# Delta stage of an eight-core block kernel: expansion, solve, turns and recurrence placed four slots later in the written order

## The chip, the cores and the metric

The kernel runs on all eight cores of one Trainium2 chip. Each core computes 128 of the 1024 tokens of the output and reads all tokens up to its own. The metric is the device time of the slowest core in microseconds (us). The engines are PE (TensorE, with PEld for its weight loads), DVE (VectorE), ACT (ScalarE), POOL (GpSimd) and SP (SyncE, which here issues all DMAs). Each engine works through its own list of instructions in order; semaphores join the lists.

## The reference, cut to what matters

The block has a modulated norm, one wide input projection, a sparse attention branch, a gated delta-rule branch of 8 heads, and a gated merge. The change lies in the delta branch. For each head, in chunks (the kernel uses 8 chunks of 128 tokens):

```
a_mat = strictly_lower((beta k) k^T * gamma)                  # one 128x128 system per chunk
sol   = triangular_solve(a_mat + I, [v beta, k beta exp(decay)])
for n in chunks:                                              # the recurrence
    v_new = u_n - w_n S;  o = qg_n S + attn_n v_new
    S     = S exp(dl_n) + kd_n^T v_new
```

Ahead of it q, k and v are projected from the normed input, convolved over 4 tokens and passed through silu.

## The kernel before, in words

`program` runs four phases: front, attention, delta, merge. `phase_delta` is written as a list of slots, 0 to 269. A slot is no length of time: every engine's block loops over the slots and issues what belongs to each, so a slot only fixes the order on each engine. Head h begins at slot 24h (`SLOTS = 24`); u is the slot counted from there. PE goes two slots at a time.

On PE a pair of slots begins with the head's projections (`project`, L113 to L115: three fp16 products for each piece of 128 rows, 12 matmuls in a pair): K in u 0 to 7, V in 8 to 15, nothing in 16 to 19, Q in 20 to 23 with only 132 columns. For heads 0 to 3 slots 14 to 21 also hold another projection (`fill`, L1712, fp32), which ACT evicts at u = 22 (L1321) before K of the next head may use that bank. For heads 4 to 7 there is no such work. Then come the recurrence steps of up to two heads (`recur`), then the head's other work.

What a head goes through, with its u before the change:

- K is convolved on DVE (L1340, u 8 to 10), passed through silu on ACT, and multiplied with itself on PE (`products`, L1569, u 12). DVE takes lengths and scales (L1352, L1369, u 12 and 13) and forms the system (`system`, L1385, u 14 and 15).
- SP writes the 16x16 diagonal blocks to DRAM and reads them back spread out (`diagonal`, L1109 and L1115, slot 15 of the head). POOL substitutes in them (L1156, L1158), for head 7 DVE does (`last_base`, L1434, slots 192 to 199).
- **Expansion** (`expand`, L1412 to L1419, DVE, u 31; 33 for heads 0 and 7) waits for POOL's substitution.
- **Solve**, doubling block size three times, each step on PE and back: `middle16` (L1609, u 34), x16 on DVE (L1505, u 35), `outer16` (L1618, u 36), subtraction and two block transposes on DVE (L1492, L1439, u 36), `middle32` (L1625, u 38), two copies on ACT (L1288, u 38), `outer32` (L1632, u 40), subtraction and three transposes on DVE (L1480, L1439, u 40), `middle64` (L1638, u 42), a copy on ACT (L1284, u 42), `outer64` (L1644, u 44), a subtraction on DVE (L1473, u 44).
- **Turns**: `turn_v` (L1580, u 42) with `values` on DVE (L1401, u 42 and 43), `turn_k` (L1586, u 44) with `keys` on DVE (L1362, u 44 and 45).
- **Recurrence**: 24 steps, one every two slots from u 44 (46 for odd heads), in three phases: a product on PE (L1654) and a residual on DVE (L1445); a product on PE (L1659, the first one L1667) and a copy on ACT (L1253); a product on PE (L1678) and the new state on DVE (L1454).

So head h's solve runs beside the projections of head h + 1, and its recurrence beside those of heads h + 2 and h + 3. After slot 191 nothing is left to project. There PE has the gate strips (L1687, slots 194 to 202) and gate sums (L1695, slots 200 and 206), the solve of head 7, and the recurrences of heads 5 to 7. `NORM`, `TURN` and `MEET` place the norm, the turn and the output products of heads 0 to 5, beside the recurrence of heads 6 and 7. Other work that stands in the order: the weight casts on ACT (L1269, slots 4, 12 and 20 of each 24) and their remainders, at slots 5 and 21 on DVE and at 13 on POOL (L1090).

Of the kernel before, what the change touches and what calls it, by code (L numbers as in the profile page):

```python
# [26 lines left out]
NT = T // P  # L27
OWN = NT - 1
KD = D // P
H = 8  # L30
# [24 lines left out]
EARLY = 6  # L55
# [913 lines left out]
SLOTS = 24  # L969
# [6 lines left out]
def phase_delta(nc, g):  # L976
# [6 lines left out]
    with ExitStack() as ctx:  # L983
# [51 lines left out]
        def heads(slot):  # L1035
            return [h for h in range(H) if 0 <= slot - SLOTS * h < LAST]

        def step_of(h, u):

            e = u - FIRST - 2 * (h % 2)  # L1040
            return e // 2 if e >= 0 and e % 2 == 0 and e // 2 < 3 * NT else None
# [24 lines left out]

        NORM = SLOTS * (EARLY - 1) + FIRST + 2 + 6 * NT + 4
        TURN, MEET = NORM + 8, NORM + 12
# [129 lines left out]
        def _(act):  # L1198
# [72 lines left out]
            for slot in range(END):  # L1271
# [7 lines left out]
                for h in heads(slot):  # L1279
                    u = slot - SLOTS * h  # L1280
                    if u == 42:
                        act.wait_ge(xm, 3 * h + 3)
                        act.wait_ge(tx, 3 * h + 2)
                        nc.scalar.copy(x64, short(2)[64:128]).then_inc(x_ok, 1)  # L1284
                    if u == 38:
                        act.wait_ge(xm, 3 * h + 2)
                        act.wait_ge(tx, 3 * h + 1)
                        nc.scalar.copy(x32[odd(0)], edges(0, 0, odd(0)))  # L1288
                        nc.scalar.copy(x32[odd(1)], edges(1, 0, odd(1))).then_inc(x_ok, 1)
# [34 lines left out]
        def _(dve):  # L1324
# [135 lines left out]
            for slot in range(END):  # L1460
# [7 lines left out]
                for h in heads(slot):  # L1468
                    u = slot - SLOTS * h
                    if u == 44:  # L1470
                        dve.wait_ge(tx, 3 * h + 3)
                        low = t2[0:64, h % 3, :, 64:128]
                        nc.vector.tensor_tensor(low, low, short(3)[0:64], ALU.subtract).then_inc(t_ok, 1)  # L1473
                    if u in (42, 43):
                        values(h, u - 42)
                    if u == 40:
                        dve.wait_ge(tx, 3 * h + 2)
# [8 lines left out]
                        flip_blocks(flip64, h, 0, 1, 1, 0).then_inc(flip_ok, 1)  # L1486
                    if u == 36:
                        dve.wait_ge(tx, 3 * h + 1)
# [10 lines left out]
                        flip_blocks(flip32, h, 2, 2, 2, 0).then_inc(flip_ok, 1)  # L1499
                    if u == 35:  # L1500
                        dve.wait_ge(xm, 3 * h + 1)
# [5 lines left out]
                        last.then_inc(x16_ok, 1)  # L1507
                    if u == (33 if h in (0, H - 1) else 31):
                        expand(h)
# [7 lines left out]
                    if u == 13:  # L1517
                        scales(h)
                    if u in (44, 45):
                        keys(h, u - 44)  # L1520
                    if u in (8, 9, 10):
# [18 lines left out]
        def _(pe):  # L1540
# [198 lines left out]
            for slot in range(0, END, 2):  # L1739
# [11 lines left out]
                for h in heads(slot):  # L1751
                    u = slot - SLOTS * h
                    for half in range(HALVES):
                        if u == 44:
                            turn_k(h, half)
                        if u == 42:
                            turn_v(h, half)
                        if u == 12:
                            products(h, half)
                    if u == 32:  # L1760
                        scores(h)
                    if u == 30:
                        turn_q(h)
                    if u == 44:
                        outer64(h)
                    if u == 42:
                        middle64(h)
                    if u == 40:
                        outer32(h)
                    if u == 38:  # L1770
                        middle32(h)
                    if u == 36:
                        outer16(h)
                    if u == 34:
                        middle16(h)
# [191 lines left out]
```

## Time and profile before

| | us |
|---|---|
| three runs | 686.28, 688.48, 691.12 |
| median | 688.48 |
| profiled execution | 688.3 |
| its span (core 5, the slowest) | 686.5 |
| spans of the eight cores | 674.9 to 686.5 |
| busy in the span: PE, DVE, ACT, POOL | 596.1, 412.0, 276.1, 177.1 |

The profiled execution has 1.8 us around its span. The busy time of PE is modelled: matmuls overlap, and 12 projection matmuls that each show 0.38 us follow each other within 2.6 us. The delta stage reaches from about 246 us to 652 us of the span.

### The profile page before, as it was taken

To read this page: it belongs to the slowest core of one execution; us is meant where nothing else is said; L and a number is where in the kernel's file an instruction comes from. 1 tells how busy PE (TensorE), PEld (TensorE's weight loads), DVE (VectorE), ACT (ScalarE), POOL (GpSimd) and SP (SyncE) were. 2 spreads that over 40 slices of the span, in tenths; PEclk is the share of its full clock that TensorE was granted. 3 is DMA by queue.
4 is the path that set the end of the run, shared out by engine and by line. 5 is a ranking of instruction groups with operands and counts; after the bars stand their busy time and mean duration, and the time that the engine had idled before them with its cause. 6 is when DMAs were issued, how large, how long until landed. Compare 5 with 4: busy or idle time off the path is not lost. (4 is left out here: it accounts for less than half of the span.)

```text
span 686.5 us, 11437 instructions; the slowest of 8 cores (674.9 to 686.5 us)
## 1 busy us (share of the span) xinstructions
PE 596.1 (87%) x4438; PEld 372.8 (54%) x4438; DVE 412.0 (60%) x899; ACT 276.1 (40%) x460; POOL 177.1 (26%) x273
## 2 busy tenths in 40 slices
PE   0599789899999889979898998999989899787875
PEld 0356338754678535445465565576665666556432
DVE  2456689999444016466476466684884957865222
ACT  3445423493343006342543453555443563523110
POOL 0100100372220022534823434244245341001000
PEclk9969899999999999989998999999999999989989
DMA  8989335438300250533624316225122230260350
GB/s 231 292 288 295 140 122 193 180 125 301 128 32 2 82 199 32 136 118 95 211 63 102 148 64 134 114 65 125 30 82 79 66 95 1 68 243 1 123 214 31
DMA packets 29734, 86.72 MB, mean 126 GB/s; under 512 B 11656, under 2 KB 13168, under 8 KB 23408
## 3 DMA queue, kind: packets, MB, share of 16 engines
q1 hardware_dynamic: 29680, 85.99, 39.2%
q8 instruction: 35, 0.57, 0.4%
q14 instruction: 19, 0.16, 0.1%
HBM read 84.88 MB, written 1.09 MB: 125 GB/s over the span
## 5 line engine op out<-in xcount | busy, mean ns | idle before, releaser
L113 PE MATMUL ps<-g_h_hi,g_w_hi 128*128 128x512 f16 (+2 forms) x368 | 131.8, 365 | 12.3 <-ACT g_late L1321 7.4
L115 PE MATMUL ps<-g_h_hi,g_w_lo 128*128 128x512 f16 (+2 forms) x368 | 131.9, 365 | 0.0
L114 PE MATMUL ps<-g_h_lo,g_w_hi 128*128 128x512 f16 (+2 forms) x368 | 131.9, 365 | 0.0
L113 PEld LDWEIGHTS ps<-g_h_hi,g_w_hi 128*128 128x128 f16 (+1 forms) x368 | 37.5, 102 | 46.8 <-issue 11.4
L1253 ACT ACTIVATE c_n_sb<-ps,c_s_neg 128x128 f32<-128x128 f32 x56 | 20.6, 367 | 94.4 <-PE ps L1659 84.1
L115 PEld LDWEIGHTS ps<-g_h_hi,g_w_lo 128*128 128x128 bf16 (+1 forms) x368 | 37.3, 101 | 38.3 <-issue 4.8
L1156 POOL TENSOR_TENSOR c_base<-g_late,c_base 128x120 f32<-128x120 f32 (+14 forms) x105 | 38.4, 366 | 70.4 <-DMA g_late<-diagonal_blocks 61.4
L114 PEld LDWEIGHTS ps<-g_h_lo,g_w_hi 128*128 128x128 f16 (+1 forms) x368 | 37.4, 102 | 32.1 <-issue 5.3
L1158 POOL TENSOR_TENSOR c_base<-c_base 128x120 f32<-128x120 f32 (+14 forms) x105 | 39.6, 377 | 8.2
L1445 DVE SCALAR_TENSOR_TENSOR c_r_sb<-ps,g_decays,c_vs 128x128 f32<-128x128 f32 x56 | 19.4, 347 | 35.1 <-PE ps L1654 35.0
L1090 POOL TENSOR_TENSOR g_w_lo<-g_w,g_w_hi 128x1024 bf16<-128x1024 f32 x7 | 14.9, 2128 | 92.5 <-ACT g_w_hi L1269 92.5
L1340 DVE SCALAR_TENSOR_TENSOR c_ky<-c_raw,g_cols,c_ky 128x1024 f32<-128x1024 f32 x24 | 30.7, 1280 | 13.2 <-ACT c_ky L1225 12.2
L1090 DVE TENSOR_TENSOR g_w_lo<-g_w,g_w_hi 128x1024 bf16<-128x1024 f32 x14 | 17.2, 1226 | 28.1 <-ACT g_w_hi L1269 28.1
L1340 DVE SCALAR_TENSOR_TENSOR c_vy<-c_raw,g_cols,c_vy 128x1024 f32<-128x1024 f32 x24 | 32.9, 1369 | 0.3
L1454 DVE SCALAR_TENSOR_TENSOR c_state<-c_state,g_decays,ps 128x128 f32<-128x128 f32 x48 | 16.5, 343 | 25.6 <-PE ps L1678 25.3
L1659 PE MATMUL ps<-c_r_sb,c_t 128*128 128x128 f32 x112 | 23.9, 296 | 8.8 <-DVE c_r_sb L1445 8.8
L1221 ACT COPY c_raw<-ps 128x512 f32<-128x512 f32 x32 | 18.5, 577 | 30.7 <-PE ps L115 30.5
L1712 PE MATMUL ps<-g_ring,g_h_own 128*128 128x512 f32 x64 | 30.6, 605 | 0.0
L1166 POOL TENSOR_TENSOR g_late<-g_late,g_csum 128x1024 f32<-128x1024 f32 x8 | 15.3, 1911 | 59.0 <-DMA g_late<-cumulative_sums 59.0
L1654 PE MATMUL ps<-c_state,c_ky 128*128 128x128 f32 x112 | 22.8, 286 | 6.1 <-DVE c_state L1454 6.1
L121 PE MATMUL ps<-g_late,g_const 128*8 128x128 f32 x48 | 7.2, 320 | 23.9 <-DVE g_late L445 23.9
L156 PE MATMUL ps<-g_ring,g_h_own 128*128 128x512 f32 x64 | 27.8, 592 | 0.0
(306 smaller groups left out, 1315.4 us busy)
## 6 DMA issues: line engine op xcount, KB each, us to landing
g_ring<-in_w_own SPq DMA_DIRECT2D x38, 1024.0 KB, 7.6
g_w<-in_w_kv SPq DMA_DIRECT2D x24, 512.0 KB, 9.2
a_ada<-in_w_mod SPq DMA_DIRECT2D x8, 1024.0 KB, 8.8
g_late<-diagonal_blocks SPq DMA_DIRECT2D x32, 256.0 KB
a_xt<-in_xt_dram SPq DMA_DIRECT2D x8, 512.0 KB, 11.1
g_late<-cumulative_sums SPq DMA_DIRECT2D x8, 512.0 KB, 4.3
g_w<-in_w_latent SPq DMA_DIRECT2D x1, 1024.0 KB, 14.8
b_uk<-in_uk_dram SPq DMA_DIRECT2D x1, 1024.0 KB, 8.2
```

The lines of the kernel that those rows point to most:

```text
L113: pe.matmul(out, a_hi, b_hi, start=first, stop=False)
L114: pe.matmul(out, a_hi, b_lo, start=False, stop=False)
L115: return pe.matmul(out, a_lo, b_hi, start=False, stop=last)
L156: last = nc.tensor.matmul(out, rows(half * HALF_K + k), g.ring[:, s % RING, k], start=(half == 0 and k == 0), stop=(half == 1 and k == HAL ...
L1090: ops.tensor_tensor(w_lo[:, m % 3], w32[:, m % 2], w_hi[:, m % 3], ALU.subtract).then_inc(w_ready, 1)
L1156: nc.gpsimd.tensor_tensor(part, table[:, j, :, j + 1:BASE], tc[:, :, j:j + 1].broadcast_to([P, NT, left]), ALU.mult).then_inc(sub, 1)
L1158: nc.gpsimd.tensor_tensor(tc[:, :, j + 1:BASE], tc[:, :, j + 1:BASE], part, ALU.subtract).then_inc(sub, 1)
L1253: nc.scalar.activation(n_sb[:, c], at(6 + c, 1), ACT.Copy, scale=(s_neg if i else s_pos)[:, i, h:h + 1]).then_inc(n_ok[c], 1)
L1340: nc.vector.scalar_tensor_tensor(out=y, in0=came, scalar=taps[:, tap:tap + 1], in1=y, op0=ALU.mult, op1=ALU.add).then_inc(conv, 1)
L1654: mm(at(6 + c, 0), ky[:, h % 4, tok], state[:, c], start=True, stop=True).then_inc(ks[c], 1)
L1659: last = mm(at(6 + c, 1), t2[:, h % 3, i], r_sb[:, c], start=True, stop=True)
L1712: last = mm(bank(FILL_BANK[n]), g.h_own[:, k], g.ring[:, s % RING, k % HALF_K], start=(k == 0), stop=(k == KD - 1))
```

## The change

A function `later(h)` gives 4 slots for heads 0 to 6 and 2 for head 7. Everything from the expansion on (expansion, solve, turns, values, keys, recurrence) is placed at v = u - later(h) where it was placed at u, on every engine. Scores, lengths, scales, systems, convolutions, casts, loads, diagonals and the filling projections keep their slots. `NORM`, and with it `TURN`, `MEET` and two DMA loads of weights that follow `MEET`, move by 4. The number of slots stays 270. No instruction is added or taken out.

```diff
+        def later(h):
+
+            return 4 if h + 1 < H else 2
+
         def step_of(h, u):
 
-            e = u - FIRST - 2 * (h % 2)
+            e = u - FIRST - later(h) - 2 * (h % 2)
...
-        NORM = SLOTS * (EARLY - 1) + FIRST + 2 + 6 * NT + 4
+        NORM = SLOTS * (EARLY - 1) + FIRST + later(EARLY - 1) + 2 + 6 * NT + 4
...
                     u = slot - SLOTS * h
-                    if u == 42:
+                    v = u - later(h)
+                    if v == 42:
                         act.wait_ge(xm, 3 * h + 3)
                         act.wait_ge(tx, 3 * h + 2)
                         nc.scalar.copy(x64, short(2)[64:128]).then_inc(x_ok, 1)
-                    if u == 38:
+                    if v == 38:
...
-                    if u == (33 if h in (0, H - 1) else 31):
+                    if v == (33 if h in (0, H - 1) else 31):
                         expand(h)
                     if u == (35 if h in (0, H - 1) else 34):
                         scores(h)
...
-                    if u in (44, 45):
-                        keys(h, u - 44)
+                    if v in (44, 45):
+                        keys(h, v - 44)
...
-                    if u == 36:
+                    if v == 36:
                         outer16(h)
-                    if u == 34:
+                    if v == 34:
                         middle16(h)
```

In the same way DVE's u == 44, 42, 43, 40, 36, 35 and PE's u == 44, 42, 40, 38 become v.

## Rows read from the trace of the kernel before

**Rows 1.** The page's first line.
```profile
span 686.5 us, 11437 instructions; the slowest of 8 cores (674.9 to 686.5 us)
```

**Rows 2.** Stretches: us, busy us of PE, PEld, DVE, ACT, POOL; clock; DMA share; GB/s.
```profile
424.18:449.73 25.55, 25.55 (x179) 14.63 (x179) 12.44 (x24) 12.44 (x23) 8.98 (x28) 0.93 0.39 126
449.73:466.39 16.66, 15.54 (x187) 13.10 (x184) 15.04 (x49) 7.32 (x14) 7.66 (x4) 0.90 0.25 68
466.39:491.74 25.35, 24.34 (x182) 14.11 (x179) 14.53 (x27) 11.47 (x22) 10.25 (x30) 1.00 0.33 84
491.74:509.07 17.33, 14.61 (x187) 11.77 (x184) 16.47 (x48) 8.59 (x16) 7.61 (x4) 1.00 0.26 66
509.07:534.55 25.48, 24.25 (x181) 14.16 (x179) 14.57 (x28) 11.64 (x22) 10.47 (x30) 1.00 0.29 84
534.55:551.90 17.35, 14.93 (x180) 12.50 (x177) 15.77 (x48) 8.74 (x16) 6.62 (x4) 0.90 0.24 67
551.90:577.93 26.03, 24.86 (x190) 14.78 (x188) 15.15 (x28) 11.57 (x22) 10.23 (x30) 1.00 0.23 61
577.93:593.50 15.57, 14.32 (x187) 11.67 (x183) 14.45 (x48) 6.65 (x14) 0.00 (x0) 1.00 0.06 7
593.50:609.48 15.98, 10.52 (x55) 4.96 (x58) 11.21 (x46) 6.79 (x14) 0.00 (x0) 0.79 0.73 232
```

**Rows 3.** Waits of PE in the delta stage: line, releaser, us, times, longest.
```profile
PE ps L1659 <- DVE c_r_sb L1445: 8.8, 10, 1.8
PE ps L113 <- ACT g_late L1321: 7.4, 3, 2.5
```

**Rows 4.** PE in order of time, head 5: start, us, instruction, [idle before].
```profile
466.39 0.38 PE L113 MATMUL ps<-g_h_hi,g_w_hi 128*128 128x512 f16 x1
...
468.98 0.38 PE L1678 MATMUL ps<-c_n_sb,c_kd 128*128 128x128 f32 x2
...
486.10 1.12 PE L1609 MATMUL ps<-g_late,c_a_t 64*64 64x32 f32 x32
...
490.68 1.12 PE L1618 MATMUL ps<-c_t,c_x 64*64 64x32 f32 x32 [0.32 <-DVE c_x L1505]
...
498.65 0.49 PE L1659 MATMUL ps<-c_r_sb,c_t 128*128 128x128 f32 x2 [1.21 <-DVE c_r_sb L1445]
...
505.72 1.15 PE L1586 MATMUL ps<-g_const,c_ky 128*128 128x128 f32 x7
506.80 1.14 PE L1644 MATMUL ps<-c_t,c_corner 64*64 64x64 f32 x16
```

**Rows 5.** DVE in order of time, head 5.
```profile
483.01 0.50 DVE L1412 STREAM_TRANSPOSE g_late<-c_base 128x128 f32<-128x128 f32 x2 [1.85 <-POOLq L1161]
...
491.85 0.85 DVE L1492 TENSOR_TENSOR c_t<-c_t,ps 64x256 f32<-64x256 f32 x2 [0.84 <-PE ps L1618]
492.74 0.88 DVE L1439 STREAM_TRANSPOSE c_flip<-c_t 32x256 f32<-32x256 f32 x2
...
495.69 2.12 DVE L1369 TENSOR_SCALAR c_sse<-c_ssk 128x8 f32<-128x8 f32 x1
```

**Rows 6.** POOL in order of time, the same stretch.
```profile
495.65 2.12 POOL L1090 TENSOR_TENSOR g_w_lo<-g_w,g_w_hi 128x1024 bf16<-128x1024 f32 x1 [12.75 <-ACT g_w_hi L1269]
```

**Rows 7.** ACT in order of time, end of head 1's projections.
```profile
325.48 0.37 ACT L1253 ACTIVATE c_n_sb<-ps,c_s_pos 128x128 f32<-128x128 f32 x1 [4.02 <-PE ps L1667]
325.87 1.28 ACT L1321 ACT_TABLE_LOAD   x1
327.16 0.60 ACT L1321 ACTIVATE g_late<-ps 128x512 f32<-128x512 f32 x1
```

**Rows 8.** DVE in order of time, ahead of head 7's expansion.
```profile
608.95 0.35 DVE L1454 SCALAR_TENSOR_TENSOR c_state<-c_state,g_decays,ps 128x128 f32<-128x128 f32 x1 [2.57 <-PE ps L1678]
```

**Rows 9.** PE in order of time, gate strips and gate sum after the projections.
```profile
609.29 1.06 PE L1687 MATMUL ps<-g_ring,g_sc_col 128*32 128x512 f32 x8
...
614.06 1.12 PE L1695 MATMUL ps<-g_late,g_const 128*128 128x512 f32 x2
```

More of the change, by code:

```diff
@@ L1469, in _ @@
                     u = slot - SLOTS * h
-                    if u == 44:
+                    v = u - later(h)
+                    if v == 44:
                         dve.wait_ge(tx, 3 * h + 3)
@@ L1473, in _ @@
                         nc.vector.tensor_tensor(low, low, short(3)[0:64], ALU.subtract).then_inc(t_ok, 1)
-                    if u in (42, 43):
-                        values(h, u - 42)
-                    if u == 40:
+                    if v in (42, 43):
+                        values(h, v - 42)
+                    if v == 40:
                         dve.wait_ge(tx, 3 * h + 2)
@@ L1499, in _ @@
                         flip_blocks(flip32, h, 2, 2, 2, 0).then_inc(flip_ok, 1)
-                    if u == 35:
+                    if v == 35:
                         dve.wait_ge(xm, 3 * h + 1)
@@ L1752, in _ @@
                     u = slot - SLOTS * h
+                    v = u - later(h)
                     for half in range(HALVES):
-                        if u == 44:
+                        if v == 44:
                             turn_k(h, half)
-                        if u == 42:
+                        if v == 42:
                             turn_v(h, half)
@@ L1763, in _ @@
                         turn_q(h)
-                    if u == 44:
+                    if v == 44:
                         outer64(h)
-                    if u == 42:
+                    if v == 42:
                         middle64(h)
-                    if u == 40:
+                    if v == 40:
                         outer32(h)
-                    if u == 38:
+                    if v == 38:
                         middle32(h)
-                    if u == 36:
+                    if v == 36:
                         outer16(h)
-                    if u == 34:
+                    if v == 34:
                         middle16(h)
```

## The prediction, made from the kernel before alone

> **What bounds the kernel now.** I read the page first: the span is 686.5 us [rows 1], and the profiled execution, at 688.3 us, lies 0.2 us under the median of the three runs, so a sum made against it stands for the runs too. Then I read the timeline of PE to find where each head's K projection and its K product begin, and asked for the busy times between these points [rows 2]: for each of heads 4 to 7, which have no filling projection, a stretch of projections and a light stretch. The reader is to see that PE is almost never idle in the first kind (0, 1.01, 1.23 and 1.17 us of some 25.5), and idle for 1.12, 2.72, 2.42 and 1.25 us in the second, where DVE is busy for 14.5 to 16.5 us of 15.6 to 17.4. So PE sets the time while it projects, and in the light stretch a chain between PE and DVE does. The waits of PE say the same: of the delta stage's idle time most is for DVE's residual, 8.8 us, and for ACT's eviction of a filling projection, three times about 2.5 us [rows 3]. After the last projection PE is busy for only 10.5 of 16.0 us (the last of [rows 2]).
>
> **What moves.** Before, `middle16` and `outer16` stand in front of the K product, under V's projections, and `middle32` to `outer64` fill the light stretch. Afterwards `middle16` to `middle64` all stand in the light stretch, and `turn_k` and `outer64` move behind the first 12 projection matmuls of the next head, which take 2.6 us (the first two of [rows 4]).
>
> - **Stretch of projections, heads 4 to 7.** Out go 1.12 + 1.12 us of `middle16` and `outer16`, in come 1.15 + 1.14 us of `turn_k` and `outer64` [rows 4]: nothing. The idle time should go: DVE waits 1.85 us for POOL at the expansion [rows 5], the residual queued behind it comes late, and so does x16 (PE waits 0.32 us, [rows 4]). The expansion, now behind K's convolution, finds POOL done. Gain 1.01 + 1.23 + 1.17 = 3.4 us.
> - **Heads 1 to 3.** Their light stretches hold filling projections, which cover the chain. Head 1 gives up 2.2 us of `middle16` and `outer16` beside V and gets them back in its light stretch, while `turn_k` and `outer64` leave it, 2.3 us, for head 2; each head passes them on, and the last lands after the projections, where PE idles. I take 2.2 us of gain. Against it: the eviction that PE waits for stood behind a 0.37 us copy, a table load of 1.28 us and itself, 0.60 us [rows 7]. Now the copy behind `middle64` stands ahead, bounded by the eviction of as many columns, 0.60 us: about 0.2 us more, three times. Net gain 1.6 us.
> - **Light stretch, heads 4 to 7.** Into its chain come `middle16` 1.12, x16, `outer16` 1.12, a subtraction 0.85 and two transposes 0.88 us [rows 4, 5]. x16 has the subtraction's shape, so I take 0.85. That is 4.8 us; 2.3 us leave with `turn_k` and `outer64`. Net 2.5 us, bounded below by nothing (should other work cover it) and above by 4.8 us (should what leaves have been covered already). I take 2.5, since PE is already waiting in this stretch, and add it to the cleanest row, head 7's 15.57 us, because the others hold low clocks (0.90) or a DVE operation of 2.12 us that comes back below. So 18.1 us each, 72.4 us for four, against 16.66 + 17.33 + 17.35 + 15.57 = 66.9: a loss of 5.5 us.
> - **After the projections.** Head 7's expansion stood behind the recurrence steps of slot 200; now those of slot 202 stand ahead too, with a gate strip on PE (1.06 us, [rows 9]) and DVE's two operations (0.35 us each by [rows 8]): 1.8 us. `outer16` rather than `middle32` now follows a gate sum of 1.12 us [rows 9], of which x16 covers 0.85: 0.3 us. Loss 2.0 us, rounded. The subtraction and `keys` of head 6 land on DVE here, under 2 us by the rows above; ahead of the expansion DVE is idle for 2.57 us [rows 8] and takes them there. The steps of heads 6 and 7 now fall into the same phase of a slot, and I cost that at nothing: one head's round trip hides the other's 0.35 us operation.
> - **Waits and queues.** ACT's square root for head h now waits for `values` at slot 23 of the head instead of 19, one slot before it is due; behind it stands V's silu, which nothing needs for 20 slots. On SP, `diagonal` waits for `middle16` of the head before, now at slot 14, one slot ahead of it, but only after it has written and awaited its blocks; behind it stand a weight load and the filling chunks. POOL's only moved work is the norm's gating, which follows head 5 as before. The output products still end before head 7's recurrence, and their DMAs come two slots nearer to its end, with the whole of the merge's first products still ahead of their use. All nothing; if that cover goes, the price is a wait like those of [rows 3], 1 to 2.5 us.
>
> Sum: -3.4 - 1.6 + 5.5 + 2.0 = +2.5 us on 688.3: **690.8 us**.
>
> **A rule on the side.** DVE's small operation of 2.12 us on 128 x 8 numbers [rows 5] began 0.04 us after POOL's remainder of 2.12 us [rows 6] and ended with it; an operation on 128 x 128 numbers takes 0.35 us [rows 8]. The Trainium skill ("SBUF — State Buffer", Who interferes with whom) says that the port pair shared by the two is an exclusive lock: the one that comes second is held for the whole instruction of the first. The rows agree with that. After the change DVE has 1.7 us less ahead of this operation (subtraction and transposes are gone from in front), so by the rows it comes before POOL's, and the forecast has no such wait. That is a rival below.
>
> **The rivals.**
>
> - *Faster: the chain shrinks.* DVE is nearly full in the light stretches; it sheds the 1.7 us ahead of the lengths, and `keys` and a subtraction move out behind it. If the idle time of PE there goes altogether (1.12 + 2.72 + 2.42 + 1.25 = 7.5 us) and nothing is paid for the longer chain, 688.3 - 3.4 - 1.6 + 2.0 - 7.5 = 677.8 us; if the chain merely costs nothing, 685.3. For it: the idle time is all behind DVE. Against: `middle16` to `middle32` add two round trips with only the recurrence steps between. Chance 0.25.
> - *Slower: the clock of PE.* Place: the light stretches of heads 4 to 7, now idler. Heads 4 and 7 ran 187 instructions there each, in 15.54 us of busy time at a granted 0.90 and in 14.32 at 1.00 [rows 2]: 1.2 us for each 0.10, as parts of the stretch fell from 2.4 to 1.2 GHz. Before, two of four fell to 0.90. At 0.85 in all four 7.3 us come on top, 698.1 us; it decides against the kernel from about 0.90 in all four (695.7). For it: 2.4 us of idleness in head 6 went with a fall; against: 2.7 us in head 5 did not. Chance 0.15. The Trainium skill ("TensorE: Matmul & The Clock Gate", What's actually happening) says that the low clock is the default and activity lifts it, which speaks against anything that thins PE's work out.
> - *Slower: the lock meets elsewhere.* If POOL's remainder again begins just before that DVE operation, in heads 4 to 6, DVE loses some 2 us in each chain, 5.9 us in all: 696.7 us. It needs K's silu, and with it ACT's cast ahead of POOL, to come as much earlier as DVE does. Chance 0.08.
> - *No effect.* A slot is only order; where every operand is there in time, moving it changes nothing. That would be the sum with its four terms near zero, 688.3 us, and is part of the forecast's spread.
>
> **The numbers.** The forecast has 0.52. Two runs of this kernel can be told apart by about 1%, 6.9 us, so "same" reaches from 681.6 to 695.4 us. The first rival's 0.25 lies mostly below that (0.20), the clock's 0.15 mostly above (0.13), the lock's 0.08 for 0.05. Faster 0.20, same 0.62, slower 0.18. The likeliest case alone, with the chain's term between nothing and its upper end (4 x 2.3 = 9.2 us more), spans 685.3 to 700, and I think its upper part unlikely. The range, 681 to 698 us, leaves out some 0.12 of the first rival and 0.08 above.
>
> **What would show it.** In the light stretches of heads 4 to 7: about 18 us each, idle time ahead of `outer16` and `middle32` for DVE, `outer64` right behind the next head's first projections. In the stretches of projections: no wait of DVE for POOL at the expansion, idle time of PE near zero. At head 1: about 2 us less up to the K of head 2. After the projections: head 7's expansion some 18 us behind the last projection instead of 16. Light stretches under 16 us at a granted 1.00 would refute the main loss; a granted clock under 0.90 in several would make the time what the second rival says.

## The result: slower by 2.6 per cent, and where the time went

The changed kernel took 706.81 us in the median of four runs (703.66 to 708.28); the kernel before took 686.28, 688.48 and 691.12 us. The ratio of the two is 1.026, with a 95% interval of 1.019 to 1.032. Timed a second time, on the chip of the last experiments, it was 1.032 (1.024 to 1.040). I had forecast 690.8 us, a range of 681 to 698 and 0.18 for slower: the time lies outside the range.

In many runs two neighbouring cores ran slower than the others at a lower clock, whatever the kernel, and a fourth run of the kernel before, 763.31 us, is left out as one of these. So I compare the median core over all runs of a kernel, which is good to some 3 us, and for causes, stage by stage, the median of the eight cores of its profiled execution.

First the page of the changed kernel (profiled execution 703.66 us): its span, the busy time of TensorE (PE), and the clock in 40 slices.

```profile
span 701.9 us, 11437 instructions; the slowest of 8 cores (689.1 to 701.9 us)
...
PE 613.0 (87%) x4438; PEld 388.1 (55%) x4438; DVE 419.0 (60%) x899; ACT 275.9 (39%) x460; POOL 177.7 (25%) x273
...
PEclk9879899999999999898998999989999898876978
```

The span grew by 15.4 us against [rows 1]. PE executes the same 4438 products as before and is busy for 613.0 instead of 596.1 us: 16.9 us more for the same work. Its idle time did not grow (88.9 us, 90.4 before). That is the mark of a lower clock, and slices 34 to 37 of the clock row (8, 8, 7, 6) show one place of it; the kernel before has no slice under 8 behind its first five:

```profile
PEclk9969899999999999989998999999999999989989
```

The busy times of the stages on the same core, the columns as in [rows 2]: first the light stretches of heads 4 to 7, then from the last projection to head 7's solve, that solve, the recurrence up to its end, and the merge.

```profile
core 3: us, PE busy (x) PEld busy (x) DVE busy (x) ACT busy (x) POOL busy (x), PEclk, DMA share, GB/s
451.81:471.72 19.91, 18.09 (x227) 15.04 (x227) 18.47 (x53) 8.75 (x15) 8.49 (x4) 0.83 0.34 77
495.02:513.92 18.90, 16.32 (x228) 13.63 (x227) 17.19 (x50) 8.58 (x15) 8.48 (x4) 0.91 0.29 77
537.27:557.75 20.48, 17.80 (x228) 15.02 (x227) 19.04 (x53) 8.75 (x15) 9.20 (x6) 0.83 0.35 83
581.05:597.79 16.74, 14.63 (x202) 12.29 (x200) 13.40 (x47) 6.34 (x12) 0.00 (x0) 0.80 0.06 5
597.79:618.47 20.68, 16.03 (x114) 9.03 (x113) 15.65 (x55) 9.20 (x20) 0.00 (x0) 0.92 0.65 212
618.47:635.94 17.47, 16.24 (x200) 14.13 (x200) 9.77 (x23) 3.64 (x9) 0.00 (x0) 0.71 0.13 53
635.94:666.63 30.69, 27.21 (x107) 18.41 (x106) 9.69 (x29) 7.75 (x21) 3.28 (x2) 0.82 0.19 69
666.63:701.89 35.26, 21.92 (x51) 9.58 (x50) 10.04 (x20) 3.80 (x11) 0.00 (x0) 0.79 0.34 119
```

In [rows 2] the granted clock of the light stretches was 0.90, 1.00, 0.90, 1.00. Now it is 0.83, 0.91, 0.83, 0.80, and the solve of head 7 has 0.71. Before, that solve, the recurrence and the merge had (core 5):

```profile
610.92:624.16 13.24, 11.77 (x201) 10.01 (x200) 9.21 (x23) 4.89 (x13) 1.12 (x1) 1.00 0.24 82
624.16:651.90 27.74, 22.31 (x103) 14.05 (x102) 8.93 (x27) 7.29 (x19) 2.15 (x2) 1.00 0.22 76
651.90:686.51 34.61, 21.28 (x51) 9.23 (x50) 10.04 (x20) 3.80 (x11) 0.00 (x0) 0.86 0.33 121
```

The light stretch of head 6 after the change, in steps of 3 us shows when it falls:

```profile
540.00:543.00 3.00, 3.00 (x37) 2.00 (x37) 2.02 (x14) 2.19 (x4) 1.34 (x1) 1.00 0.43 120
...
546.00:549.00 3.00, 1.76 (x46) 1.35 (x45) 2.90 (x5) 0.73 (x2) 2.23 (x2) 1.00 0.19 48
549.00:552.00 3.00, 1.88 (x32) 1.66 (x34) 2.97 (x4) 0.62 (x2) 3.00 (x2) 0.61 0.14 14
552.00:555.00 3.00, 3.00 (x33) 2.94 (x28) 2.91 (x7) 0.92 (x2) 1.12 (x1) 0.50 0.23 57
555.00:558.00 3.00, 3.00 (x27) 2.60 (x26) 2.94 (x5) 0.54 (x3) 0.89 (x3) 0.75 0.74 149
```

PE does `middle16`, `outer16` and `middle32` with a pause of 0.3 us ahead of the second and one of 1.2 us ahead of the third; behind them the clock drops to 0.50 (1.2 GHz, the lower of its two levels), and from 552 us on PE is busy without a pause, because its products take up to twice as long. In the timeline of PE in the solve of head 7 that reads so (start, duration, line):

```profile
618.47 1.12 PE L1615 MATMUL ps<-g_late,c_a_t 64*64 64x32 f32 x32 [0.37 <-DVE g_late L1420]
619.52 1.12 PE L1701 MATMUL ps<-g_late,g_const 128*128 128x512 f32 x2
...
624.08 0.69 PE L1631 MATMUL ps<-c_flip,c_a_t 32*32 32x32 f32 x32 [1.23 <-DVE c_flip L1444]
...
627.85 1.91 PE L1586 MATMUL ps<-g_const,c_vy 128*128 128x128 f32 x8
629.70 1.97 PE L1644 MATMUL ps<-c_corner,c_a_t 64*64 64x64 f32 x16
```

`middle64`, 1.97 us here, took 1.14 us of the same 16 products in the light stretch of head 6, where the clock had risen again.

By the median of eight cores (where a row holds several stages, their medians added) the terms of the sum came out so. "Low" is the time at the lower clock, twice the missing share of the granted clock times the length. The light stretch of head 7 and the row below it meet at the end of the last projection.

| stage | forecast | before, us (low) | after, us (low) | change |
|---|---|---|---|---|
| heads 1 to 3, both stretches | -1.6 | 143.1 | 142.5; second time 149.6 | -0.7; +6.5 |
| projections, heads 4 to 7 | -3.4 | 99.9 | 94.9 | -5.0 |
| light stretches, heads 4 to 7 | +5.5 | 67.9 (10.2) | 79.3 (27.3) | +11.4 |
| last projection to solve of head 7 | +1.8 | 17.7 (6.8) | 20.7 (3.4) | +3.0 |
| solve of head 7 | +0.3 | 13.2 (0) | 17.4 (10.2) | +4.2 |
| recurrence to its end | 0 | 27.7 (0) | 30.0 (8.5) | +2.3 |
| merge | 0 | 34.5 (9.8) | 35.0 (11.0) | +0.5 |
| median core, whole span | +2.5 | 681.3 (69.5) | 696.1 (102.7) | +14.8 |

33.2 us more at half clock cost PE at most half of that, 16.6 us, where it is busy throughout: enough for the whole loss.

### The profile page after: what moved, and what is told of

Its sections match the earlier page's. It is cut to its first block and busy times, and to the rows that moved or that the text cites. A ratio compares the mean times of both kernels' runs of the same rounds, so it can differ in the third digit from the quotient of the medians.

```text
span 701.9 us, 11437 instructions; the slowest of 8 cores (689.1 to 701.9 us)
## 1 busy us (share of the span) xinstructions
PE 613.0 (87%) x4438; PEld 388.1 (55%) x4438; DVE 419.0 (60%) x899; ACT 275.9 (39%) x460; POOL 177.7 (25%) x273
## 5 line engine op out<-in xcount | busy, mean ns | idle before, releaser
L113 PE MATMUL ps<-g_h_hi,g_w_hi 128*128 128x512 f16 (+2 forms) x368 | 135.2, 372 | 13.0 <-ACT g_late L1326 8.0
L114 PE MATMUL ps<-g_h_lo,g_w_hi 128*128 128x512 f16 (+2 forms) x368 | 135.2, 372 | 0.0
L115 PE MATMUL ps<-g_h_hi,g_w_lo 128*128 128x512 f16 (+2 forms) x368 | 134.3, 369 | 0.0
L113 PEld LDWEIGHTS ps<-g_h_hi,g_w_hi 128*128 128x128 f16 (+1 forms) x368 | 38.4, 104 | 48.1 <-issue 20.7
L1257 ACT ACTIVATE c_n_sb<-ps,c_s_neg 128x128 f32<-128x128 f32 x56 | 20.6, 368 | 98.4 <-PE ps L1665 82.0
L1345 DVE SCALAR_TENSOR_TENSOR c_vy<-c_raw,g_cols,c_vy 128x1024 f32<-128x1024 f32 x24 | 39.4, 1643 | 0.4
L1345 DVE SCALAR_TENSOR_TENSOR c_ky<-c_raw,g_cols,c_ky 128x1024 f32<-128x1024 f32 x24 | 30.7, 1280 | 14.6 <-ACT c_ky L1229 13.4
L1162 POOL TENSOR_TENSOR c_base<-c_base 128x120 f32<-128x120 f32 (+14 forms) x105 | 36.3, 346 | 8.2
L1170 POOL TENSOR_TENSOR g_late<-g_late,g_csum 128x1024 f32<-128x1024 f32 x8 | 15.7, 1959 | 63.8 <-DMA g_late<-cumulative_sums 63.8
L1094 DVE TENSOR_TENSOR g_w_lo<-g_w,g_w_hi 128x1024 bf16<-128x1024 f32 x14 | 18.5, 1319 | 19.2 <-ACT g_w_hi L1273 19.0
L1665 PE MATMUL ps<-c_r_sb,c_t 128*128 128x128 f32 x112 | 25.8, 321 | 4.6 <-DVE c_r_sb L1450 4.6
L1665 PEld LDWEIGHTS ps<-c_r_sb,c_t 128*128 128x128 f32 x112 | 20.9, 217 | 13.3 <-DVE c_r_sb L1450 8.0
L156 PE MATMUL ps<-g_ring,g_h_own 128*128 128x512 f32 x64 | 27.8, 592 | 0.0
L1660 PEld LDWEIGHTS ps<-c_state,c_ky 128*128 128x128 f32 x112 | 20.7, 214 | 12.5 <-DVE c_state L1459 5.3
## 6 DMA issues: line engine op xcount, KB each, us to landing
g_w<-in_w_latent SPq DMA_DIRECT2D x1, 1024.0 KB, 15.1
```

The lines of the kernel that those rows point to most:

```text
L113: pe.matmul(out, a_hi, b_hi, start=first, stop=False)
L114: pe.matmul(out, a_hi, b_lo, start=False, stop=False)
L115: return pe.matmul(out, a_lo, b_hi, start=False, stop=last)
L156: last = nc.tensor.matmul(out, rows(half * HALF_K + k), g.ring[:, s % RING, k], start=(half == 0 and k == 0), stop=(half == 1 and k == HAL ...
L1094: ops.tensor_tensor(w_lo[:, m % 3], w32[:, m % 2], w_hi[:, m % 3], ALU.subtract).then_inc(w_ready, 1)
L1162: nc.gpsimd.tensor_tensor(tc[:, :, j + 1:BASE], tc[:, :, j + 1:BASE], part, ALU.subtract).then_inc(sub, 1)
```

## The experiments

Fourteen runs, each a small edit. Their stages, in us, the time at the lower clock behind the stroke; "head 7" is from the end of the last projection to its solve:

| kernel | median core | light 4 | light 5 | light 6 | light 7 | head 7 | solve 7 | recurrence | merge |
|---|---|---|---|---|---|---|---|---|---|
| before | 681.3 | 16.7/3.4 | 17.3/1.7 | 18.8/5.1 | 15.3/0 | 17.7/6.8 | 13.2/0 | 27.7/0 | 34.5/9.8 |
| after | 698.5 | 20.8/6.8 | 20.9/6.8 | 20.9/6.8 | 16.7/6.8 | 20.7/3.4 | 17.4/10.2 | 30.0/8.5 | 35.0/11.0 |
| after_again | 700.2 | 20.8/6.8 | 21.0/6.8 | 21.0/6.8 | 16.7/6.8 | 20.8/3.4 | 17.4/10.2 | 30.5/10.2 | 35.3/12.2 |
| held | 693.3 | 20.3/1.7 | 19.3/0 | 20.8/3.4 | 15.1/0 | 21.6/6.8 | 14.8/0 | 29.5/6.8 | 35.1/12.4 |
| held_more | 697.6 | 19.9/0 | 21.2/3.4 | 21.3/3.4 | 15.5/0 | 21.9/6.8 | 15.8/0 | 29.6/6.8 | 35.0/12.5 |
| held_thin | 751.5 | 29.7/17.1 | 29.6/17.1 | 31.2/20.5 | 25.4/16.1 | 24.0/10.4 | 25.2/13.7 | 30.5/10.2 | 35.2/12.3 |
| first_step_old | 687.5 | 15.8/0 | 16.4/1.7 | 16.8/3.4 | 13.6/3.4 | 20.9/6.8 | 14.5/0 | 29.6/6.8 | 35.2/11.1 |
| only_last | 687.8 | 16.7/3.4 | 17.2/0 | 18.0/3.4 | 15.3/0 | 17.3/5.1 | 15.6/6.8 | 30.8/9.8 | 34.2/10.3 |
| phase_kept | 698.2 | 20.6/6.8 | 21.0/6.8 | 20.9/6.8 | 16.8/6.8 | 22.3/6.8 | 15.2/6.8 | 28.6/4.9 | 35.0/14.5 |
| tapered | 691.6 | 20.8/6.8 | 21.5/6.8 | 20.9/6.8 | 15.3/0 | 17.4/6.8 | 13.5/0 | 27.3/0 | 34.9/12.4 |
| gates_along | 695.5 | 20.8/6.8 | 21.1/6.8 | 20.8/6.8 | 16.7/6.8 | 20.7/10.2 | 13.8/0 | 29.4/6.8 | 34.4/9.8 |
| even_end | 695.7 | 20.7/6.8 | 20.9/6.8 | 20.5/6.8 | 18.5/6.8 | 18.9/6.8 | 13.3/0 | 28.0/0.9 | 34.4/10.0 |
| first_old_old_end | 684.0 | 15.8/1.7 | 18.1/1.7 | 20.3/6.8 | 15.3/0 | 16.7/5.1 | 13.5/0 | 27.3/0 | 34.8/9.5 |
| spread | 686.6 | 18.6/6.8 | 17.7/0 | 20.6/6.8 | 15.3/0 | 17.0/6.8 | 13.5/0 | 27.3/0 | 34.7/9.9 |
| both_undone | 683.9 | 15.7/1.7 | 17.9/6.8 | 17.7/3.4 | 13.4/0 | 17.1/6.8 | 14.8/0 | 27.8/0.3 | 35.0/12.6 |

The kernel before is in the row of its first profile; over the runs beside the experiments its median core was between 681.0 and 683.0 us.

### Is it the clock, or the waits?

**held.** In the changed kernel:

```diff
+ def hold(h, n):                 # heads 3 to 7, bank 0, idle there
+     ...                         # waits until the bank is free
+     for _ in range(n):
+         mm(bank(0), g.h_hi[:, 0, 0:P], g.h_hi[:, 0, 0:BANK], start=True, stop=True)
+ hold(h, 3)  ->  outer16(h);   hold(h, 4)  ->  middle32(h)
+ hold(h, 2)  ->  outer32(h);   hold(h, 2)  ->  middle64(h)
```

> The changed kernel with products of 128 x 512 that nothing reads, put on TensorE ahead of outer16 (3), middle32 (4), outer32 (2) and middle64 (2) of heads 3 to 7, in a bank that lies idle there; nothing else differs. They are 55 products, at most 55 x 0.22 = 12 us if none lay in idle time (0.22 us is a third of a projection row at full clock, 0.65 us per triple). Theory A (the clock: the changed kernel keeps PE at 1.2 GHz some 15 us more per core in the light stretches and behind the last projection, and PE pays half of that): the granted clock of the light stretches of heads 4 to 7 comes back from 0.82 to 0.91 to over 0.95, the stretch behind the last projection too, and the time falls below 701 us although work was added. Theory B (the chain: with five steps in the light stretch PE simply waits longer for DVE, the low clock is a by-product that costs little): the time is 707 us or more, up to 716.

Work was added and the median core fell from 698.5 to 693.3 us. The profiled run took 701.65 us (its median core 695.3), just over the 701 that I had named; the stages carry the reading. The windows of core 3: light stretches of heads 4, 5 and 7, and the solve of head 7.

```profile
441.67:460.52 18.85, 17.10 (x238) 13.07 (x237) 17.15 (x51) 8.73 (x15) 7.63 (x4) 1.00 0.25 78
483.83:502.96 19.13, 17.02 (x239) 12.93 (x237) 17.02 (x51) 8.56 (x15) 7.62 (x4) 1.00 0.31 82
...
571.58:586.69 15.11, 14.30 (x210) 10.63 (x209) 12.90 (x46) 6.34 (x12) 0.00 (x0) 1.00 0.06 7
...
608.30:623.05 14.75, 14.00 (x211) 10.82 (x211) 9.68 (x23) 3.63 (x9) 0.00 (x0) 1.00 0.17 70
```

At a granted 1.00 these take 18.9, 19.1, 15.1 and 14.8 us with 9 to 11 products more in each, against 20.8, 20.9, 16.7 and 17.4 in the changed kernel (medians). The clock is the cause of a large part, not a by-product. It did not come back everywhere: light stretch 6 and the recurrence still fell on most cores, light stretch 4 on half of them, light stretch 5 on three. The idle time of PE here is 2.1 us in the median of light stretch 5, where the changed kernel has 3.4, so 1.3 of the 2.4 us added (11 of 0.22 us) lie in former idle time and 1.1 on the path. The stretch at full clock without them would be about 18 us (an estimate from these rows), close to the 18.1 us of the forecast.

**held_more.** As held, with 3, 4, 4, 4 products, and 3 ahead of `outer64` of head 7.

> The changed kernel with more of the products that nothing reads: ahead of outer16 (3), middle32, outer32 and middle64 (4 each) of heads 3 to 7, ahead of outer64 of head 7 (3): 78 in all, 16.8 us of work at full clock. In the run with 55 of them the light stretches that held 1.00 throughout took 18.8 to 19.1 us (heads 4 to 6) instead of 20.9, the solve of head 7 14.75 instead of 17.4, but light stretch 6 still fell on six of eight cores. Theory A: with more of them fewer stretches fall; a stretch without low clock takes 19 to 19.7 us, still under 20.8. Against it: the stretches take 20.8 us or more although the clock is full, that is, the waits and not the clock set their length.

Stretches without low clock took 19.5 to 20.3 us, the 0.9 us of added products longer than in held; two of them still fell on most cores. I had said 19 to 19.7 us. Nothing is gained beyond held: what is added is now paid in full.

### Idle time, or small products?

**held_thin.** As held, but with `mm(bank(0)[0:64, 0:32], ident[0:64, 0:64], ident[0:64, 0:32])`, six times as many.

> As the run with 55 unread products of 128 x 512 in the changed kernel, at the same places and for about the same time (2.3 us a head by the 35 ns that one of outer16's takes), but small ones, 66 of 64 x 32 a head instead of 11. There the low clock in the light stretches of heads 4 to 7 came down from 6.8 us in each to 1.7, 0, 3.4 and 0, and the solve of head 7 from 10.2 to 0. Theory A1 (what matters is that PE stands idle in the light stretch): small products fill the idle time as well, the low clock goes as it did there, light stretches of 19 to 19.5 us. Theory A2 (small products lift the clock no more than idle time does): 6.8 us or more of low clock stay in each of these stretches, which then take 21 to 23 us, and the solve of head 7 keeps its 10 us of it.

The light stretches of heads 4 and 5 on core 7, and the line of the added products on that core (busy, mean ns, idle before):

```profile
447.39:477.02 29.63, 29.63 (x359) 27.01 (x359) 17.91 (x54) 8.74 (x15) 14.22 (x20) 0.71 0.38 98
500.32:529.94 29.62, 29.62 (x361) 26.97 (x359) 18.45 (x54) 8.58 (x15) 14.42 (x21) 0.71 0.44 96
...
L1616 PE MATMUL ps<-g_const 64*64 64x32 f32 x660 | 61.1, 262 | 0.0
```

PE is not idle for one hundredth of a microsecond in these stretches, and the clock is at its lower level for 17 of 29.6 us. So the clock needs no idle time to fall: small products did not hold it up here either. Theory A2 holds, A1 is refuted. The products of held were f16 and large, those here f32 and small; the gate's products of gates_along below are f32 with 512 columns and went with a full clock, which speaks for the size, but no run varied rows, columns and type one at a time. The price that I had set was off: an fp32 product shows as two records (660 for 330), so 35 ns was half of one, and at the lower clock the 66 of a head cost 9 us instead of 2.3.

**first_step_old.** In the changed kernel the first step of the solve goes back under V's projections:

```diff
- if v == (33 if h in (0, H - 1) else 31): expand(h)
+ if u == (33 if h in (0, H - 1) else 31): expand(h)
- if v == 34: middle16(h)      ->  + if u == 34
- if v == 35: x16              ->  + if u == 35
- if v == 36: outer16(h), subtraction, transposes of corner 32  ->  + if u == 36
```

> The changed kernel with the expansion, middle16, x16, outer16, the subtraction behind it and the two transposes of the corner 32 back at their old slots, under V's projections; middle32 to outer64, the turns and the recurrence stay four slots late. The median core was 681 us before and 696 to 698 us changed. Theory A (the clock falls because middle16 and outer16, 64 matmuls of 64 x 32 that do little, now stand in the light stretch beside the other thin steps): the light stretches of heads 4 to 7 fall from 20.8, 20.9, 20.9 and 16.7 us to 14 to 16.5, with 0 to 3.4 us of low clock in each instead of 6.8; the stretches of projections of heads 5 to 7 go from 23.3 to about 25.6; the median core ends within 3 us of 681 plus what head 7 costs behind the last projection, 2 to 6: 682 to 690 us. Theory D (the late turns, outer64 and recurrence make the loss): 6.8 us of low clock stay in each light stretch and the median core stays over 692 us.

The light stretches came to 15.8, 16.4, 16.8 and 13.6 us, all shorter than in the kernel before, with 0 to 3.4 us of low clock. The projections of heads 5 to 7 took 25.6 us each. The median core was 687.5 us (683.9 in the profile): 11 of the 16 us are back. What is left is the end: 20.9 + 14.5 + 29.6 + 35.2 against 17.7 + 13.2 + 27.7 + 34.5 us. Light stretch 4 on core 0, at 1.00 where core 3 of the changed kernel has 0.83:

```profile
442.68:458.47 15.79, 13.05 (x166) 10.33 (x163) 15.14 (x45) 6.40 (x13) 7.62 (x4) 1.00 0.27 72
```

Theory D is refuted: the late turns, `outer64` and recurrence are not what lowers the clock in the light stretches. The edit takes DVE's part of that step out of them as well, so it shows that the step does it, not which of its parts.

### The end behind the last projection

**only_last.** `return 0 if h + 1 < H else 2`.

> Heads 0 to 6 as before the change, only head 7 two slots later: the part of the change behind the last projection alone. My prediction put it at +2.0 us: 690.5 us. If the end behind the last projection loses its 7.6 us by head 7's lateness alone: 696 us. If it loses them to the phase of heads 6 and 7 (which here is a third one, neither the old nor the new) or to what head 6 leaves behind: 688 to 691 us.

The median core was 687.8 us, 5.7 more than the kernel before in the runs beside it (682.1), between the 2.0 and the 7.6 us of the expectations. Nothing but head 7 moved, and solve and recurrence lost 2.4 and 3.0 us to 6.8 and 9.8 us of low clock. The way to the solve did not get longer (17.3 against 17.7 us). So the two slots themselves cost nothing here; what cost 5 us goes with the clock.

**phase_kept.** `return 4`, for head 7 too.

> The changed kernel with head 7 four slots later as well (instead of two), so the steps of heads 6 and 7 keep the order to each other that they had before the change, and head 7's solve starts two slots later still. Theory C (the same phase of heads 6 and 7 is what makes the end long: from the last light stretch to the last recurrence step 65.7 us instead of 57.9): that part falls to about 60 us and the time to 701 us or less, although head 7 is later. Theory A (the clock, whatever the phase): the solve of head 7 and the recurrence behind it stay at 0.75 to 0.85, and the time is 705 to 710 us.

The end took 66.1 us up to the last recurrence step (22.3 + 15.2 + 28.6), against 58.7 before and 68.2 changed; the median core 698.2. Theory C is refuted: with heads 6 and 7 in their old phase the end is still 7.4 us longer. Theory A holds for the solve (a granted 0.77 by the median) and not for the recurrence (0.92), and the lowest time of five runs, 713.7 us, lies above what either had named.

**gates_along.** The gate's chunks two slots later, `START = ... SLOTS * H + 4 + 6 * (n - BESIDE)` instead of `+ 2`.

> The changed kernel with the four halves and two sums of the gate's chunks, the last filling products, two slots later as well, so that head 7's solve has the same of them beside it as before the change. Theory E (the solve of head 7 falls to the low clock because it moved past these filling products): the solve of head 7 goes from 17.4 us, 10.2 of them at the low clock, to 13.3 us with none, the recurrence behind it from 30.0 to 28 us, and the time by 4 to 6 us. If the clock falls there for another reason (what head 6 leaves, the idle time ahead of the expansion): solve and recurrence as in the changed kernel, the time 0 to 2 us more.

The windows of core 4, solve of head 7 and recurrence:

```profile
612.11:625.87 13.76, 11.88 (x201) 10.05 (x200) 9.43 (x23) 4.11 (x10) 0.00 (x0) 1.00 0.30 114
625.87:655.25 29.38, 25.32 (x106) 16.79 (x106) 9.60 (x29) 7.53 (x21) 3.28 (x2) 0.88 0.20 72
```

The solve is back at 13.8 us and full clock, on all eight cores, and the median core fell by 3.0 us (4.7 against after_again), where I had expected 4 to 6: the solve's fall came from its new place beside the gate's products of 128 x 512. Before, the last strip stood right ahead of `middle16` and the last sum between `outer16` and `middle32` [rows 9]; changed, that sum comes a step earlier, ahead of `outer16` (619.52 above); which of the two matters is not shown. The low clock ahead of the solve rose from 3.4 to 10.2 us and cost nothing, 20.7 us both times. The recurrence still falls.

**even_end.** `return 4 if h < H - 3 else 2`, and the gate's chunks two slots later as above: the whole end keeps its old order.

> Heads 0 to 4 four slots later as in the changed kernel, heads 5, 6 and 7 two, and the gate's chunks two as well: everything behind the last projection keeps the order that it had before the change, only two slots farther back. Theory E (the low clock behind the last projection comes from the order there, solve and recurrence without the filling products beside them): solve 13.3 us and recurrence 27.7 us with no low clock, as before the change, merge 34.5; from the last projection to the solve of head 7 18 to 20 us. The light stretches stay at 20.9 us, so the median core stands at 690 us. If the recurrence falls again as with the gate's chunks alone moved along (29.4 us, 6.8 of them low): it is head 7's distance from what stands ahead, and the median core stands at 692 to 694 us.

Solve 13.3, recurrence 28.0 with 0.9 us low, merge 34.4 us. Theory E holds: the lateness itself does not lower the clock there, the changed order does. The median core was 695.7, not 690 us. The light stretch of head 7 is 1.8 us longer with the turns of head 6 in it; the rest is not worked out, and heads 1 to 3 alone took between 139 and 152 us from core to core here.

**tapered.** `return (4, 4, 4, 4, 2, 2, 0, 0)[h]`.

> Heads 0 to 3 four slots later as in the changed kernel, heads 4 and 5 two, heads 6 and 7 none: the light stretches of heads 1 to 4 hold all of the change, those of heads 5 and 6 half of it, and the end behind the last projection is that of the kernel before. If the parts add as in the two profiles (heads 1 to 4 cost 3.0 + 0.6 - 0.2 + 2.7 us, heads 5 and 6 about nothing, the end 8): 695 us. If the loss is all in the end and in head 7: 690 us. If the light stretches at full clock gain as my prediction had it (heads 1 to 3: -1.6 us): 686 to 689 us.

The median core was 691.6 us, 9.5 more than the kernel before beside it, where I had expected 6 at most. The end is as before (17.4, 13.5, 27.3 us), light stretch 7 too; but light stretches 5 and 6, which I had counted at nothing, keep 6.8 us of low clock each although heads 4 and 5 are only two slots late. Together with even_end and first_step_old: the losses in the light stretches and at the end are separate.

### Both causes out, and attempts at a faster kernel

**both_undone.** first_step_old and even_end together.

> The two causes that the runs before point to are taken out of the changed kernel at once, the delay of the rest stays: the first step of the solve (expansion to the transposes of corner 32) at its old slots, under V's projections, and the end with the order of the kernel before, only two slots later (heads 5 to 7 and the gate's chunks two slots late). Sum from the stages already measured: 683.9 us for the run with the first step old, less its end (20.9 + 14.5 + 29.6 + 35.2), plus the end of even_end (18.9 + 13.3 + 28.0 + 34.4), plus 1.9 us for the turns and outer64 of head 6, which stay ahead of the last projection's end: 680.2 us for the median core, against 681 to 683 before the change. If the delay itself costs something that is in neither cause: 685 us or more, with the surplus in a stretch of projections. If the low clock simply comes at another place: 683 to 688 us, with 3.4 to 6.8 us more of it somewhere.

690.4 to 695.2 us in the runs compared, a ratio of 1.005 (1.002 to 1.009) to the kernel before, where the changed kernel on the same chip has 1.032. The median core was 683.9, not 680.2 us. The two causes are about 2.7 of the 3.2%. The rest, about 0.5%, is not explained by single rows; the solve takes 14.8 instead of the 13.3 us I counted on, and projections of heads 2 to 4 have 2.0 to 2.5 us more each, which their light stretches give back only in part (1.0 to 1.6 us each).

**first_old_old_end** (first_step_old with the list of tapered) and **spread** (that, and `middle32` and its copies at u = 38 as well):

> As the run with the first step of the solve at its old slots, and with the taper 4, 4, 4, 4, 2, 2, 0, 0 for the rest, so that the end is that of the kernel before. That run gained 6.2 us in the light stretches of heads 4 to 7 against the kernel before, gave 4.2 back in the stretches of projections, and lost 6.3 us behind the last projection. With the old end: solve 13.3, recurrence 27.5, merge 34.6 us; median core 679 to 682 us, level with the kernel before (682 to 683) or up to 0.5% faster. If the light stretches of heads 5 to 7 go back to what the kernel before has: 682 to 684 us.

> As first_old_old_end, with middle32 at its old slot too (under V's last projections), so that the light stretch holds only outer32, middle64 and the recurrence steps, outer64 and the turns lie under the next K. Theory A (thin steps are best put under projections): light stretches of heads 4 and 5 about 1 us shorter than there with at most 3.4 us of low clock, stretches of projections about 1 us longer, median core 678 to 682 us. If the chain through DVE and not the clock sets the light stretch, nothing changes against first_old_old_end within 1 us.

Ratios of 1.004 (0.999 to 1.010) and 1.009 (1.004 to 1.014). With heads 4 and 5 two slots late, light stretch 6 is back at 6.8 us of low clock. `middle32` under V's projections did not help: light stretch 4 has 6.8 us of low clock in spread, 1.7 without that move. Theory A's gain did not come. With fewer small products in the stretch, PE waits longer between those of the recurrence (3.2 us in all, 2.6 without the move); on core 0 the clock fell at 454.6 us, between these two:

```profile
452.29 0.49 PE L1684 MATMUL ps<-c_n_sb,c_kd 128*128 128x128 f32 x2 [1.66 <-ACT c_n_sb L1257]
...
455.32 0.80 PE L1660 MATMUL ps<-c_state,c_ky 128*128 128x128 f32 x2 [1.63 <-DVE c_state L1459]
```

So here a fall went with pauses, as in held_thin with small products and no pause, and putting small products under projections is no general cure.

**merge_held.** The kernel before, with 12, 2 and 2 unread products of 128 x 512 ahead of three waits of PE in the merge.

> The kernel before the change with 16 products of 128 x 512 that nothing reads in a bank that lies idle in the merge: 12 where TensorE waits 3.2 us for the last heads' norms, 2 ahead of each of two later waits. The low clock of 6.8 us right behind the recurrence goes, and with it about 3 us of the merge's 34.5: 31 to 32 us, and the median core 678 to 679 us instead of 681 to 682. If the merge waits for DVE and DMAs instead: 34 to 35 us, at whatever clock.

The merge took 36.4 us, more than the 34.5 before, and its low clock rose from 9.8 to 12.1 us. On the one core whose clock did come up (0.91 over the merge) it still took 35.2 us. The median core was 684.5 us, against 683.1 of the kernel before beside it. The products were paid for and bought nothing; the expected 3 us are refuted.

**after_again.** The changed kernel once more.

> The changed kernel itself, on the chip of the experiments, for the comparison by stages: light stretches of heads 4 to 7 of 20.8, 20.9, 20.9 and 16.7 us with 6.8 us of low clock in each, solve of head 7 17.4 and recurrence 30 us; median core 695 to 699 us. If light stretches or solve come out otherwise by more than 1 us, the stages of the other runs can't be set against the first profile.

Light stretches 4 to 7 and the end agree with the first profile to 0.5 us. Head 1 does not: its light stretch took 28.5 instead of 24.6 us. The rows of the first profile show what happens there, DVE, POOL and PE in turn:

```profile
309.15 1.87 DVE L1374 TENSOR_SCALAR c_sse<-c_ssk 128x8 f32<-128x8 f32 x1
...
311.30 2.15 DVE L1378 TENSOR_TENSOR c_s_pos<-c_rec,g_beta 128x8 f32<-128x8 f32 x1
...
308.70 2.29 POOL L1170 TENSOR_TENSOR g_late<-g_late,g_csum 128x1024 f32<-128x1024 f32 x1 [0.89 <-DMA g_late<-cumulative_sums]
311.08 2.34 POOL L1174 TENSOR_TENSOR g_late<-g_late,g_const 128x1024 f32<-128x1024 f32 x1
...
315.62 1.12 PE L1624 MATMUL ps<-c_t,c_x 64*64 64x32 f32 x32 [3.18 <-DVE c_x L1511]
```

Head 0's expansion now stands in the same slot as head 1's scales and ahead of them. They now meet POOL's two operations on the decay spans, and two operations of 128 x 8 numbers last until POOL's have ended. The four small operations take 4.3 to 4.5 us together on five of the eight cores in the first profile and on all eight in the second, and PE waits 3.2 us here. That is not all of it. In the first profile the light stretch took 22.8 to 24.1 us on the three cores where those operations took 2.1 to 2.6, 24.5 to 24.6 on two of the five, where PE waited 2.2 to 2.3 us and the clock stayed up; on the other three PE waited 3.2 to 4.2 us, the clock was low for 3.4 to 6.8 us, and the stretch took 26.9 to 29.4. In the second the clock fell in this stretch on all eight cores, with waits of 2.1 to 4.2 us. Head 1's projections, 20.5 to 25.8 us from core to core, add to the spread; no run explains that. At head 5 the same operation is free now:

```profile
498.18 0.17 DVE L1374 TENSOR_SCALAR c_sse<-c_ssk 128x8 f32<-128x8 f32 x1
```

## Why the prediction was wrong, point by point

- **Projections, heads 4 to 7: -3.4, measured -5.0.** The idle time went as forecast, but by the median there was less of it than on the one core that I had read (0.9, 0.6 and 0.4 us to nothing in heads 5 to 7). Another 1 us a head was busy time, which I had put at nothing, among it two of 28 recurrence products that moved to the light stretch.
- **Heads 1 to 3: -1.6, measured -0.7 and +6.5.** That the first value is near the forecast is luck: head 1's projections lost 5.3 us, and the three light stretches, which I had taken to cover the chain, grew by 3.1, 0.9 and 0.8. The step missed head 0's expansion landing ahead of head 1's scales, and the clock that fell behind the wait. I took the lock of DVE and POOL as a rival for heads 4 to 6, where it is gone in every core (0.72 us for the four small operations, up to 2.67 before), as the forecast said, and did not look for it at head 1. The Trainium skill ("SBUF — State Buffer", Who interferes with whom) has the second of the two held for the whole instruction of the first; both pairs of rows above agree.
- **Light stretches: +5.5, measured +11.4.** This is the first mis-sized term: the sum put the clock's cost there at nothing. Chain and order were right: idle time ahead of `outer16` and `middle32`, `outer64` behind the next head's first projections, and idle time up by 5.0 us over four heads (6.9 to 11.9). The other 6.4 us are busy time of PE, with 17.1 us more at 1.2 GHz. (The head 6 row that I subtracted ends 0.6 us early: head 7's first projection starts at 552.51. The forecast loss would have been 4.9 us with it.) I had taken the clock as a rival at 0.15, priced at 1.2 us for 0.10 (about 18 against 20.9 us at 0.83 makes it 1.7) and judged by idle time, of which the profile before had examples both ways. held and held_thin show that idle time alone was the wrong thing to look at. What counted, by first_step_old, is that the first step left the projections, between which `middle16` and `outer16` stood in [rows 4], and joined the other small products.
- **Waits there.** Waits of PE for x16 came to 5.2 us in five places with the 3.2 of head 1, waits for the transposes of corner 32 to 5.5 in five; the residual's fell from the 8.8 of [rows 3] to 4.6:

```profile
PE ps L113 <- ACT g_late L1326: 8.0, 3, 2.7
PE ps L1631 <- DVE c_flip L1444: 5.5, 5, 1.2
PE ps L1624 <- DVE c_x L1511: 5.2, 5, 3.2
PE ps L1665 <- DVE c_r_sb L1450: 4.6, 3, 2.5
```

  The eviction that fills wait for rose from 7.4 to 8.0 us, the 0.2 three times that I had put there.
- **After the projections: +2.0, measured +10.0.** The second mis-sized term. Of the way to head 7's solve, +1.8 was forecast and +3.0 measured; the difference lies with light stretch 7 (+1.4 instead of +2.5), as `turn_v`, `middle64`, `turn_k` and `outer64` of head 6 stand behind the last projection. Solve, recurrence and merge, at +0.3 together, cost 7.0 us. I had costed the in-phase steps at nothing, and phase_kept bears that out: with the old phase solve and recurrence are 3.7 us shorter, and 7.1 us less low clock there (18.8 to 11.7) is worth up to 3.5 of it. What I had not priced at all is the clock behind the last projection. My rival for the clock named the light stretches alone.
- **The other rivals.** The chain did not shrink. What my list of signs said about the clock ("under 0.90 in several") came true in three of the four stretches of core 3, and in all four by the median.
- **A rule on the side.** The Trainium skill ("TensorE: Matmul & The Clock Gate", What's actually happening) says that the low clock is the default and that activity lifts it. held agrees: 11 products of 128 x 512 a head brought stretches back to 1.00. In the same page's section "HAM oscillation — how this bites in real kernels" the clock falls in pauses between bursts of products. Head 1's light stretch fits that in the first profile: it fell on the cores where PE had waited 3.2 to 4.2 us. In light stretch 6 and in the solve the longest pause just ahead of the fall is 1.2 us, and in held_thin there is none: by the measurement, PE that shows as busy with small products can lose the clock.

## What to carry to other kernels

Before moving small products, look at what they stand between: under dense projections they cost their own time, side by side they can halve TensorE's clock, and the busy column, which counts both alike, won't show the danger. Moving more of them out can lose it too, if PE then waits (spread). Compare busy time for the same number of instructions and the granted clock by stage, for the end of the kernel as well as for its loop. When an order is shifted by whole slots, list for each engine what now shares a slot with what: one expansion ahead of one small operation made PE wait 2 to 4 us in a head that had looked safe.

## What the runs showed that I had not expected

- Small products and the clock: light stretches with 0.00 us of idle time on PE ran at a granted 0.71 (held_thin), and the same stretches with 2.0 us of idle time and 11 products of 128 x 512 at 1.00 (held).
- Four gate halves and two sums, moved by two slots, decide over the clock of the solve beside them: 3.4 to 10.2 us low on the eight cores at their old slots, none on any when they move with the solve (after, gates_along).
- What stays open: the recurrence falls by 6.8 us of low clock in first_step_old and gates_along and hardly in even_end. That its order beside the output products decides it is the likeliest reading, but no run moved those alone.
